# Order of the ScalarE and VectorE work at the head of the feed-forward stages

## Chip, cores and metric

The kernel runs on one core of one Trainium2 chip. A core has five engines that run at once: TensorE (PE in the rows; its weight loads are PEld), VectorE (DVE), ScalarE (ACT), GpSimd (POOL) and SyncE (SP), which here issues most transfers. Each engine takes its own instructions strictly in the order in which they are written, and engines wait for each other by semaphores. The metric is the device time of one execution, in microseconds (us), lower is better.

## The reference, cut to what matters

The model works on 256 tokens of width 1024. There are two blocks of two layers. In the first block, each layer is a feed-forward stage, a mixer (neighbourhood attention and a Fourier mix) and a second feed-forward stage. In the second block each layer is another mixer and one feed-forward stage. That makes six feed-forward stages, and all of the change lies in them, but for one transfer:

```
def rms_norm(x, g):
    y = xf * lax.rsqrt(jnp.mean(xf * xf, axis=-1, keepdims=True) + RMS_EPS)
    return (y * g).astype(x.dtype)

def swiglu(x, w_in, w_out):        # w_in: 1024 x 5632, w_out: 2816 x 1024
    g, u = jnp.split(x @ w_in, 2, axis=-1)
    return (jax.nn.silu(g) * u) @ w_out
```

All values are float32. The kernel reaches that accuracy by splitting each operand into a high and a low part and adding three products of them.

## The kernel before

**Units of weight.** Weights come from memory as units of 128x2048 values. Each unit is copied to a rounded high part by ScalarE (`whi`, line 1108, the cast) and its low part is the difference, computed by VectorE (`wlo`, line 1643). TensorE then runs three products for each pair of tiles (lines 2271 to 2273). There are three slots for the split units and three for raw ones. Every split on VectorE has to wait for its cast, and every cast for TensorE to be done with the slot.

**A feed-forward stage.** It has 42 units, numbered 0 to 41. Units 0 and 1 make the first block of gate and up columns, 2 and 3 the second ("plain" blocks). Then come three groups (`i` = 0, 1, 2). A group has one plain block of two units (`qa`, `qb`; 5 and 7 in group 0) and seven "sum" units (4, 8, 6, 9, 11, 13, 15 in group 0), which compute a pair of column blocks with seven products of half blocks in place of eight: the weights of a sum unit can be sums of two raw halves (`first_sum`, `second_sum`, `third_sum`, lines 1658, 1665, 1669), and the other operand is one of four "forms" of the normed input. The down units multiply the activations by the output weights.

**The forms.** `joined_operand` (line 1705) adds the high and low part of the transposed input; `form(0)` to `form(3)` (line 1713) are differences and sums of its quarters, `form_hi_part` (ScalarE, line 1170) and `form_lo_part` (VectorE, line 1717) split them. They are wanted first by sum unit 8, well into group 0.

**The activations.** When a block of TensorE is done, ScalarE computes `silu` of the gate half (line 1139) and VectorE the `product` with the up half (line 1690). Both scale by `rstd`, the inverse root of the row means. It is computed by GpSimd (`norm`, lines 811 and 813: add epsilon, then a power), from the row sums of ScalarE. TensorE then transposes the activations (`turn`, line 2392). In the second plain block TensorE waits once in this way: after unit 2 it transposes the products of block 0, `turn(acc[2], act, 0, 2)`, for which `product(0, 1)` has to be done. In group 0 it waits for block 1, in the line `pe.wait_ge(s.act_ready, ...)` and in `turn(acc[3], act, 0, 4)`.

**Start of a stage.** `begin` (or `begin_first` in the first stage of the program, whose input comes from memory) splits units 1 and 2 and the transposed input, and ScalarE makes the row sums. In the stages that follow ScalarE and VectorE go on with unit 3 and the forms, and wait for `rstd` only ahead of the first `silu` and the first `product`.

The order of all of this is written out by hand in the functions `ffn` of each engine.

Of the kernel before, what the change touches and what calls it, by code (L numbers as in the profile page):

```python
# [351 lines left out]
def build(nc, a, out):  # L352

    with ExitStack() as ctx:
# [209 lines left out]
        def _(sp):  # L564
# [31 lines left out]
            def ffn(w_in, w_out, l, rnd, f, beside={}):  # L596
# [65 lines left out]
                for i in range(GROUPS):  # L662
# [23 lines left out]
            for l in range(DEPTH):  # L686
# [10 lines left out]

                def second_tables():
                    sp.dma_start(consts_b[:, 0:CB_COLS], a["consts_b"]).then_inc(s.consts_b_landed, 16)
# [44 lines left out]
                for n in range(2):  # L744
                    block_units("mix_w_o", l, D, 0, n * BANK, BANK, 20 + 2 * n, rm)
                ffn("ffn2_w_in", "ffn2_w_out", l, r2, 2 * l + 1,
                    {14: next_gain} if l == 0 else {14: next_gains, 25: second_tables})
# [265 lines left out]
        def _(act_e):  # L1013
# [22 lines left out]
            def begin(rnd, n, o):  # L1036
# [6 lines left out]
                squares(n, 1)  # L1043

# [20 lines left out]
            def begin_first(rnd, n, o):  # L1065
# [31 lines left out]
                half_refill(0, rnd + 1, 1)  # L1097

            def ffn(rnd, f, n, o):
# [78 lines left out]
                if f > 0:  # L1178
                    loaded_hi(3)
                act_e.wait_ge(s.rstd_ready, 2 * n + 2)  # L1180
                silu(0, 0)
                silu(0, 1)
                form_hi_part(0)
                form_hi_part(1)
                form_hi_part(2)
                for i in range(GROUPS):
# [11 lines left out]
                    if i == 0:  # L1198
                        form_hi_part(3)
# [8 lines left out]
                    if i == 0:  # L1208
                        loaded_hi(DOWN_UNITS[0])
                        silu(2, 1)  # L1210
                        second_product(0)
                        summed_hi(0, 4)
# [6 lines left out]
                    else:  # L1219
                        silu(2 + i, 1)  # L1220
                        summed_hi(i, 4)
                        second_product(i)
                        loaded_hi(DOWN_UNITS[3 * i])
# [19 lines left out]
            def mixer_a(l):  # L1243
                rnd, r, o = mixa_stage(l)
                begin(rnd, r, o)
                act_e.wait_ge(s.rstd_ready, 2 * r + 2)
# [292 lines left out]
        def _(v):  # L1539
# [49 lines left out]
            def begin_first(rnd, n, o):  # L1589
# [29 lines left out]
                for h in range(2):  # L1619
                    half_refill(0, rnd + 1, h)  # L1620

            def begin(rnd, n, o, gain):
# [8 lines left out]
                if not gain:  # L1631
                    refill(2, rnd)

            def ffn(rnd, f, n, o, factor, start=False, next_gain=None):
# [85 lines left out]
                if start:  # L1720
                    v.wait_ge(s.rstd_ready, 2 * n + 2)
                    product(0, 0)
                    product(0, 1)
                    joined_operand()
                    form(0)
                    form(1)
                    form(2)
                    first_sum(0)
                else:
                    joined_operand()  # L1730
                    form(0)
                    form(1)
                    loaded_lo(3)
                    v.wait_ge(s.rstd_ready, 2 * n + 2)
                    product(0, 0)
                    product(0, 1)
                    form_lo_part(0)
                    form(2)
                    form_lo_part(1)
# [1184 lines left out]
```

## Time and profile before

| quantity | value |
|---|---|
| median of 3 runs | 1582.46 us (1582.24 to 1582.72) |
| profiled execution, device time | 1582.46 us |
| its span, first to last instruction | 1580.6 us |
| around the span | 1.9 us |
| TensorE busy | 1565.3 us, 99% of the span |
| VectorE, ScalarE, GpSimd busy | 1231.4, 918.5, 215.8 us |
| mean granted TensorE clock | 0.999 |

"Busy" of TensorE overlaps: a product that takes 0.39 us starts 0.227 us after the one before it, so idle time shows only where a wait is longer than the overlap. How much TensorE lost at a place is best read from the starts of its instructions.

### The profile page before, as it was taken

The numbers are of one execution on the slowest core, as the hardware profiler recorded it, in microseconds if no ns is written. First come the engines' busy times: TensorE is split into PE (matmuls) and PEld (weight loads), VectorE is DVE, ScalarE is ACT, GpSimd is POOL, SyncE is SP. The second block draws the span as 40 slices with busy tenths as digits, with TensorE's granted clock in tenths as the row PEclk, the third lists the DMA queues.
The fourth block names the chain that finished last, engine by engine and source line by source line (L and its number), as shares of the span: only waits on it lengthen the run. The fifth ranks groups of instructions, "written<-read, shape, count | busy, mean of one in ns | idle before, by whom it ended". The sixth has DMA issues, their size and how long they took to land.

```text
span 1580.6 us, 18701 instructions
## 1 busy us (share of the span) xinstructions
PE 1565.3 (99%) x7346; PEld 1296.4 (82%) x7346; DVE 1231.4 (78%) x1109; ACT 918.5 (58%) x1036; POOL 215.8 (14%) x271
## 2 busy tenths in 40 slices
PE   8999999999999999999999999999999999999998
PEld 6888888888888888888888888788888888888886
DVE  7878756678887988875677888777888777798785
ACT  6565555646555556555565665566556556665654
POOL 1132012011000113210201000131200002110000
PEclk9999999999999999999999999999999999999999
DMA  9978665558685678866556877661777665287762
GB/s 306 281 215 235 224 211 161 186 186 259 212 259 160 225 236 225 232 213 213 164 169 194 259 238 240 166 197 55 253 236 218 213 196 167 90 264 233 223 187 83
DMA packets 182415, 327.28 MB, mean 207 GB/s; under 512 B 13029, under 2 KB 77945, under 8 KB 182329
## 3 DMA queue, kind: packets, MB, share of 16 engines
q1 hardware_dynamic: 169064, 300.66, 57.0%
q0 software_dynamic: 12960, 24.94, 8.8%
q8 instruction: 58, 0.95, 0.3%
q10 hardware_dynamic: 304, 0.50, 0.1%
q14 instruction: 29, 0.23, 0.0%
HBM read 322.88 MB, written 2.88 MB: 206 GB/s over the span
## 4 chain that ended last, share of the span: by engine, by line
PE 90%; DMA 4%; DVE 2%; ACT 1%; issue 1%; POOL 1%; SPq 0%; POOLq 0%; DVEq 0%; ACTq 0%
PE pg L2271 19%; PE pg L2273 19%; PE pg L2272 19%; PE acc L2271 9%; PE acc L2273 9%; PE acc L2272 9%; DMA raw<-in_ffn_w_in 3%; PE pg L2392 1%; DVE wlo L1643 1%; PE pg L2284 1%; ACT whi L1108 1%; DMA raw<-in_w_in 1%; PE acc L2572 0%; PE acc L2554 0%; PE acc L2701 0%
## 5 line engine op out<-in xcount | busy, mean ns | idle before, releaser
L2271 PE MATMUL pg<-whi,xTh 128*128 128x512 f32 (+1 forms) x1096 | 436.5, 398 | 4.5 <-DVE wlo L1643 4.4
L2273 PE MATMUL pg<-whi,xTl 128*128 128x512 f32 (+1 forms) x1096 | 426.6, 389 | 0.0
L2272 PE MATMUL pg<-wlo,xTh 128*128 128x512 f32 (+1 forms) x1096 | 425.9, 389 | 0.0
L1643 DVE TENSOR_TENSOR wlo<-raw,whi 128x2048 fp32r<-128x2048 f32 x143 | 327.3, 2289 | 65.3 <-ACT whi L1108 64.7
L1108 ACT ACTIVATE whi<-raw 128x2048 fp32r<-128x2048 f32 x143 | 273.9, 1915 | 141.6 <-PE pg L2273 61.9
L1643 DVE TENSOR_TENSOR wlo<-work,whi 128x2048 fp32r<-128x2048 f32 x90 | 209.5, 2329 | 86.2 <-ACT whi L1108 86.0
L1108 ACT ACTIVATE whi<-work 128x2048 fp32r<-128x2048 f32 x90 | 172.6, 1918 | 131.5 <-PE pg L2273 56.8
L2271 PEld LDWEIGHTS pg<-whi,xTh 128*128 128x128 f32 x1096 | 206.2, 188 | 48.7 <-DVE wlo L1643 4.2
L1543 DVE TENSOR_TENSOR wlo<-raw,whi 128x2048 fp32r<-128x2048 f32 (+1 forms) x87 | 198.6, 2282 | 59.4 <-ACT whi L1020 59.1
L2273 PEld LDWEIGHTS pg<-whi,xTl 128*128 128x128 f32 x1096 | 205.9, 188 | 42.5
L2272 PEld LDWEIGHTS pg<-wlo,xTh 128*128 128x128 f32 x1096 | 206.3, 188 | 40.3 <-issue 1.0
L2271 PE MATMUL acc<-whi,bTh 128*128 128x512 f32 (+1 forms) x572 | 225.7, 395 | 0.0
L2273 PE MATMUL acc<-whi,bTl 128*128 128x512 f32 (+1 forms) x572 | 222.6, 389 | 0.0
L2272 PE MATMUL acc<-wlo,bTh 128*128 128x512 f32 (+1 forms) x572 | 222.1, 388 | 0.0
L1020 ACT ACTIVATE whi<-raw 128x2048 fp32r<-128x2048 f32 (+1 forms) x87 | 164.9, 1898 | 71.2 <-PE acc L2273 46.0
L2273 PEld LDWEIGHTS acc<-whi,bTl 128*128 128x128 f32 x572 | 107.4, 188 | 22.7
L2272 PEld LDWEIGHTS acc<-wlo,bTh 128*128 128x128 f32 x572 | 107.6, 188 | 21.0
L2271 PEld LDWEIGHTS acc<-whi,bTh 128*128 128x128 f32 x572 | 107.5, 188 | 21.2
L2271 PE MATMUL pg<-whi,bTh 128*128 128x512 f32 (+1 forms) x178 | 71.3, 401 | 1.8 <-DVE wlo L1643 1.8
L2273 PE MATMUL pg<-whi,bTl 128*128 128x512 f32 (+1 forms) x178 | 69.3, 390 | 0.0
L2272 PE MATMUL pg<-wlo,bTh 128*128 128x512 f32 (+1 forms) x178 | 69.1, 388 | 0.0
L811 POOL TENSOR_TENSOR ms<-ss,eps 128x1 f32<-128x1 f32 x16 | 19.1, 1197 | 348.0 <-ACT work L1027 348.0
(277 smaller groups left out, 1947.2 us busy)
## 6 DMA issues: line engine op xcount, KB each, us to landing
raw<-in_ffn_w_in SPq DMA_DIRECT2D x124, 512.0 KB, 5.3
raw<-in_ffn_w_out SPq DMA_DIRECT2D x88, 512.0 KB, 4.5
raw<-in_mix_w_in SPq DMA_DIRECT2D x64, 512.0 KB, 4.5
raw<-in_w_gate_up SPq DMA_DIRECT2D x64, 512.0 KB, 4.9
work<-in_ffn_w_in SPq DMA_DIRECT2D x48, 512.0 KB, 6.8
raw<-in_w_down SPq DMA_DIRECT2D x44, 512.0 KB, 4.3
work<-in_ffn_w_in POOLq DMA_DIRECT2D x24, 512.0 KB, 7.0
raw<-in_w_in SPq DMA_DIRECT2D x24, 512.0 KB, 4.9
```

Of the source, the lines that this page charges most:

```text
L811: pool.tensor_tensor(sums, mean, eps[:, 0:n], ALU.add).then_inc(ms_sem, 1)
L1020: act_e.activation(whi[:, slot, 0:cols], raw[:, slot, 0:cols], ACT.Copy).then_inc(s.w_hi_ready, 1)
L1108: act_e.activation(whi[:, u % SLOTS, :], source, ACT.Copy).then_inc(s.w_hi_ready, 1)
L1543: v.tensor_tensor(wlo[:, slot, 0:cols], raw[:, slot, 0:cols], f32(whi[:, slot, 0:cols]), ALU.subtract)\
L1643: v.tensor_tensor(wlo[:, u % SLOTS, :], source, f32(whi[:, u % SLOTS, :]), ALU.subtract).then_inc(s.w_lo_ready, 1)
L2271: pe.matmul(dst, xh, wh, start=first and i == 0, stop=False, skip_group_check=onto)
L2272: pe.matmul(dst, xh, wl, start=False, stop=False, skip_group_check=onto)
L2273: mm = pe.matmul(dst, xl, wh, start=False, stop=last and i == len(pairs) - 1, skip_group_check=onto)
L2284: tr = pe.transpose(pg[b][t][:, c * P:(c + 1) * P], xn[:, t, at:at + P], ident[:, :])
L2392: tr = pe.transpose(bank[:, c * T + t * P:c * T + (t + 1) * P], source[:, t, at + c * P:at + (c + 1) * P], ident[:, :])
```

## The change

Five edits, all in the order of instructions; none is added or removed but waits.

1. The wait for `rstd` moves to the end of `begin` and `begin_first`, on ScalarE and VectorE, so ahead of unit 3 and of the joined operand. (The first mixer had that wait right behind `begin` already; for it nothing changes.)
2. In stages two to six, the forms come ahead of unit 3 and of the second half of the product of block 0. On both engines all four forms are now done before the groups begin, except the last low part.
3. Within group 0 VectorE makes the second sum ahead of unit 5, puts both products of block 1 behind unit 5, and the third sum ahead of unit 9. In every group the second product (and `silu`) of the plain block moves behind the split of sum unit `m` = 4.
4. TensorE waits for both products of block 1 before the plain block of group 0, and in groups 1 and 2 makes one of two transposes in the middle of a down unit.
5. SyncE issues the upper up block of group 0 ahead of unit 5, and the table `consts_b` in the fourth stage at unit 14 in place of 25.

```diff
@@ SyncE, ffn, per group
-                    if i:
-                        up_block(i, 1, up_k1)
+                    up_block(i, 1, up_k1)
                     plain(2 + i, 0)
                     gate_block(i, 1)
-                    if i == 0:
-                        up_block(i, 1, up_k1)
...
@@ ScalarE, begin and begin_first; VectorE likewise with v.wait_ge
                 squares(n, 1)
+                act_e.wait_ge(s.rstd_ready, 2 * n + 2)
...
@@ ScalarE, ffn
-                if f > 0:
+                if f == 0:
+                    silu(0, 0)
+                    silu(0, 1)
+                    form_hi_part(0)
+                    form_hi_part(1)
+                    form_hi_part(2)
+                else:
+                    form_hi_part(0)
+                    silu(0, 0)
+                    form_hi_part(1)
+                    form_hi_part(2)
                     loaded_hi(3)
-                act_e.wait_ge(s.rstd_ready, 2 * n + 2)
-                silu(0, 0)
-                silu(0, 1)
-                form_hi_part(0)
-                form_hi_part(1)
-                form_hi_part(2)
+                    silu(0, 1)
+                form_hi_part(3)
...
@@ VectorE, ffn
+                joined_operand()
+                form(0)
+                form(1)
+                form_lo_part(0)
+                if not start:
+                    product(0, 0)
+                form(2)
+                form_lo_part(1)
+                form_lo_part(2)
+                form(3)
+                if not start:
                     loaded_lo(3)
-                    v.wait_ge(s.rstd_ready, 2 * n + 2)
-                    product(0, 0)
                     product(0, 1)
-                    form_lo_part(0)
-                    form(2)
-                    form_lo_part(1)
-                    first_sum(0)
+                first_sum(0)
...
@@ TensorE, ffn, group 0 and groups 1, 2
-                        pe.wait_ge(s.act_ready, ACTS * f + 3)
+                        pe.wait_ge(s.act_ready, ACTS * f + 4)
...
                         turn_first(i - 1, True)
-                        turn_first(i - 1, False)
...
-                        down(3 * i)
+                        down(3 * i, lambda: turn_first(i - 1, False))
```

**VectorE, head of the second feed-forward stage.** Line numbers shift by one in the changed file. The rows before, from `form(0)`, `form(1)` to the first split of group 0:

```order
L1713 TENSOR_TENSOR xn<-xn 128x4x128 [waits form_sum] x2
L1643 TENSOR_TENSOR wlo<-raw,whi 128x2048 [waits w_hi_ready]
L1690 SCALAR_TENSOR_TENSOR work<-pg,rstd,work 128x256 [waits silu_ready,rstd_ready]
L1690 SCALAR_TENSOR_TENSOR work<-pg,rstd,work 128x256 [waits silu_ready]
L1717 TENSOR_TENSOR bTl<-xn,bTh 128x512 [waits form_hi]
L1713 TENSOR_TENSOR xn<-xn 128x4x128 [waits form_sum]
L1717 TENSOR_TENSOR bTl<-xn,bTh 128x512 [waits form_hi]
L1658 TENSOR_TENSOR work<-raw,work 128x2048 [waits raw_landed1,chunk_landed0]
L1643 TENSOR_TENSOR wlo<-raw,whi 128x2048 [waits w_hi_ready]
```

And the rows now, over the same stretch:

```order
L1714 TENSOR_TENSOR xn<-xn 128x4x128 [waits form_sum] x2
L1718 TENSOR_TENSOR bTl<-xn,bTh 128x512 [waits form_hi]
L1691 SCALAR_TENSOR_TENSOR work<-pg,rstd,work 128x256 [waits silu_ready]
L1714 TENSOR_TENSOR xn<-xn 128x4x128 [waits form_sum]
L1718 TENSOR_TENSOR bTl<-xn,bTh 128x512 [waits form_hi]
L1718 TENSOR_TENSOR form_parts<-xn,form_parts 128x512 [waits form_hi]
L1714 TENSOR_TENSOR xn<-xn 128x4x128 [waits form_sum]
L1644 TENSOR_TENSOR wlo<-raw,whi 128x2048 [waits w_hi_ready]
L1691 SCALAR_TENSOR_TENSOR work<-pg,rstd,work 128x256 [waits silu_ready]
L1659 TENSOR_TENSOR work<-raw,work 128x2048 [waits raw_landed1,chunk_landed0]
L1644 TENSOR_TENSOR wlo<-raw,whi 128x2048 [waits w_hi_ready]
```

The second product of block 0 (the second L1690, now L1691) was fourth and is ninth; three low parts and two forms stand between the first two forms and it.

**VectorE, the same stage, from the split of unit 4 to that of unit 6.** Before:

```order
L1643 TENSOR_TENSOR wlo<-raw,whi 128x2048 [waits w_hi_ready]
L1697 TENSOR_TENSOR bTl<-acc,bTh 128x512 [waits actT_hi]
L1690 SCALAR_TENSOR_TENSOR work<-pg,rstd,work 128x256 [waits silu_ready]
L1643 TENSOR_TENSOR wlo<-raw,whi 128x2048 [waits w_hi_ready]
L1690 SCALAR_TENSOR_TENSOR work<-pg,rstd,work 128x256 [waits silu_ready]
L1713 TENSOR_TENSOR xn<-xn 128x4x128 [waits form_sum]
L1717 TENSOR_TENSOR form_parts<-xn,form_parts 128x512 [waits form_hi]
L1643 TENSOR_TENSOR wlo<-raw,whi 128x2048 [waits w_hi_ready]
```

Now:

```order
L1644 TENSOR_TENSOR wlo<-raw,whi 128x2048 [waits w_hi_ready]
L1666 TENSOR_TENSOR work<-work 128x2048 [waits w_sum_ready,chunk_landed1]
L1698 TENSOR_TENSOR bTl<-acc,bTh 128x512 [waits actT_hi]
L1644 TENSOR_TENSOR wlo<-raw,whi 128x2048 [waits w_hi_ready]
L1691 SCALAR_TENSOR_TENSOR work<-pg,rstd,work 128x256 [waits silu_ready] x2
L1718 TENSOR_TENSOR form_parts<-xn,form_parts 128x512 [waits form_hi]
```

The second sum (L1666) stands between units 4 and 5, and both products of block 1 behind unit 5.

**ScalarE, head of the second feed-forward stage.** Line numbers are four lower in the changed file. The rows before:

```order
L1108 ACTIVATE whi<-raw 128x2048 [waits unit_done,raw_landed0]
L1139 ACT_TABLE_LOAD [waits ffn_t0_done]
L1139 ACTIVATE work<-pg,rstd 128x256 [waits rstd_ready]
L1139 ACTIVATE work<-pg,rstd 128x256 [waits unit_done]
L1170 ACTIVATE bTh<-xn 128x512 [waits form_sum] x2
```

And now:

```order
L1166 ACTIVATE bTh<-xn 128x512 [waits form_sum,rstd_ready]
L1135 ACT_TABLE_LOAD
L1135 ACTIVATE work<-pg,rstd 128x256 [waits ffn_t0_done]
L1166 ACTIVATE bTh<-xn 128x512 [waits form_sum]
L1166 ACTIVATE form_parts<-xn 128x512 [waits form_sum]
L1104 ACTIVATE whi<-raw 128x2048 [waits unit_done,raw_landed0]
L1135 ACTIVATE work<-pg,rstd 128x256 [waits unit_done]
```

The load of the table for `silu` and the first `silu` are now behind the high part of form 0, and the cast of unit 3 and the second `silu` behind those of forms 1 and 2.

## Rows read from the trace of the kernel before

**Rows 1.** The profile's page: busy time of the engines, chain that ended last.
```profile
PE 1565.3 (99%) x7346; PEld 1296.4 (82%) x7346; DVE 1231.4 (78%) x1109; ACT 918.5 (58%) x1036; POOL 215.8 (14%) x271
PE 90%; DMA 4%; DVE 2%; ACT 1%; issue 1%; POOL 1%; SPq 0%; POOLq 0%; DVEq 0%; ACTq 0%
```

**Rows 2.** Waits of PE and PEld: waiter, waited for, us in total, times, longest.
```profile
PE pg L2271 <- DVE wlo L1643: 6.2, 5, 1.8
...
PEld pg L2271 <- ACT held L1166: 2.3, 6, 0.4
```

**Rows 3.** Timeline of PE, second and third stage: start us, us, instruction.
```profile
359.62 0.60 PE L2392 MATMUL acc<-ident,work 128*128 128x128 f32 x4
359.97 0.47 PE L2271 MATMUL pg<-whi,xTh 128*128 128x512 f32 x1
...
368.24 0.39 PE L2271 MATMUL pg<-whi,xTh 128*128 128x512 f32 x1
...
539.30 0.60 PE L2392 MATMUL acc<-ident,work 128*128 128x128 f32 x4
```

**Rows 4.** Timeline of GpSimd: the row scales, second stage and first mixer.
```profile
349.26 1.86 POOL L811 TENSOR_TENSOR ms<-ss,eps 128x1 f32<-128x1 f32 x1 [3.72 <-ACT work L1027]
351.19 2.49 POOL L813 TENSOR_TENSOR rstd<-ms,neghalf 128x1 f32<-128x1 f32 x1
...
201.26 0.55 POOL L813 TENSOR_TENSOR rstd<-ms,neghalf 128x1 f32<-128x1 f32 x1
```

**Rows 5.** Timeline of VectorE, head of the second stage.
```profile
348.79 2.28 DVE L1543 TENSOR_TENSOR wlo<-raw,whi 128x2048 fp32r<-128x2048 f32 x1
350.98 2.29 DVE L1705 TENSOR_TENSOR xn<-xTh,xTl 128x2048 f32<-128x2048 f32 x1
353.31 1.29 DVE L1713 TENSOR_TENSOR xn<-xn 128x512 f32<-128x512 f32 x2
...
356.72 0.87 DVE L1690 SCALAR_TENSOR_TENSOR work<-pg,rstd,work 128x256 f32<-128x256 f32 x2
357.50 0.68 DVE L1717 TENSOR_TENSOR bTl<-xn,bTh 128x512 fp32r<-128x512 f32 x1
...
359.31 2.28 DVE L1658 TENSOR_TENSOR work<-raw,work 128x2048 f32<-128x2048 f32 x1
361.51 2.28 DVE L1643 TENSOR_TENSOR wlo<-raw,whi 128x2048 fp32r<-128x2048 f32 x1
```

**Rows 6.** Groups of ScalarE by line; count, busy us, mean ns.
```profile
L1139 ACT ACT_TABLE_LOAD x4 | 5.1, 1283 | 0.1
```

**Rows 7.** Timeline of ScalarE, head of the second stage.
```profile
354.95 0.84 ACT L1139 ACTIVATE work<-pg,rstd 128x256 f32<-128x256 f32 x2
355.68 1.15 ACT L1170 ACTIVATE bTh<-xn 128x512 fp32r<-128x512 f32 x2
...
359.36 1.90 ACT L1108 ACTIVATE whi<-raw 128x2048 fp32r<-128x2048 f32 x1
```

**Rows 8.** Timeline of VectorE in the first stage.
```profile
23.20 2.28 DVE L1705 TENSOR_TENSOR xn<-xTh,xTl 128x2048 f32<-128x2048 f32 x1
...
28.49 2.29 DVE L1658 TENSOR_TENSOR work<-raw,work 128x2048 f32<-128x2048 f32 x1 [1.08 <-DMA raw<-in_ffn_w_in]
30.70 2.28 DVE L1643 TENSOR_TENSOR wlo<-raw,whi 128x2048 fp32r<-128x2048 f32 x1
```

**Rows 9.** Timeline of ScalarE in the first stage: casts of units 4 and 5.
```profile
28.42 1.92 ACT L1108 ACTIVATE whi<-raw 128x2048 fp32r<-128x2048 f32 x1 [0.35 <-DMA raw<-in_ffn_w_in]
...
31.97 1.92 ACT L1108 ACTIVATE whi<-raw 128x2048 fp32r<-128x2048 f32 x1 [1.15 <-DMA raw<-in_ffn_w_in]
```

**Rows 10.** Timeline of PE in the first stage: products of units 4 and 5.
```profile
33.04 0.50 PE L2271 MATMUL pg<-whi,xTh 128*128 128x512 f32 x1 [1.78 <-DVE wlo L1643]
...
37.52 0.47 PE L2271 MATMUL pg<-whi,xTh 128*128 128x512 f32 x1 [1.47 <-DVE wlo L1643]
```

**Rows 11.** Timeline of PE: its first four products of 512 columns.
```profile
2.01 2.08 PE L2334 MATMUL acc<-bTl 128*128 128x512 f32 x4 [2.01 <-DVE bTl L2254]
```

More of the change, by code:

```diff
@@ L1097, in begin_first @@
                 half_refill(0, rnd + 1, 1)
+                act_e.wait_ge(s.rstd_ready, 2 * n + 2)
             def ffn(rnd, f, n, o):
@@ L1210, in ffn @@
                         silu(2, 1)
+                        summed_hi(0, 4)
                         second_product(0)
-                        summed_hi(0, 4)
                         loaded_hi(DOWN_UNITS[1])
@@ L1219, in ffn @@
                     else:
-                        silu(2 + i, 1)
                         summed_hi(i, 4)
                         second_product(i)
+                        silu(2 + i, 1)
                         loaded_hi(DOWN_UNITS[3 * i])
@@ L1620, in begin_first @@
                     half_refill(0, rnd + 1, h)
+                v.wait_ge(s.rstd_ready, 2 * n + 2)
             def begin(rnd, n, o, gain):
@@ L1632, in begin @@
                     refill(2, rnd)
+                v.wait_ge(s.rstd_ready, 2 * n + 2)
             def ffn(rnd, f, n, o, factor, start=False, next_gain=None):
@@ L1743, in ffn @@
                     loaded_lo(SUM_UNITS[i][0])
+                    second_sum(i)
                     if i == 0:
-                        if start:
-                            form_lo_part(0)
-                            form_lo_part(1)
                         product_lo(0)
+                    else:
+                        pair_product(i - 1, 0)
+                    loaded_lo(qa)
+                    if i == 0:
                         product(1, 0)
-                        loaded_lo(qa)
                         product(1, 1)
-                        form(3)
-                        form_lo_part(2)
-                        loaded_lo(SUM_UNITS[0][2])
                         form_lo_part(3)
-                        loaded_lo(qb)
-                        product_lo(1)
-                        second_sum(0)
-                        summed_lo(0, 1)
-                        summed_lo(0, 3)
+                    loaded_lo(SUM_UNITS[i][2])
+                    if i:
+                        pair_product(i - 1, 1)
+                    loaded_lo(qb)
+                    if i == 0:
+                        product_lo(1)
+                    summed_lo(i, 1)
+                    third_sum(i)
+                    summed_lo(i, 3)
+                    product(2 + i, 0)
+                    if i == 0:
                         loaded_lo(DOWN_UNITS[0])
-                        third_sum(0)
-                        product(2, 0)
                         product(2, 1)
@@ L1774, in ffn @@
                     else:
-                        second_sum(i)
-                        pair_product(i - 1, 0)
-                        loaded_lo(qa)
-                        loaded_lo(SUM_UNITS[i][2])
-                        pair_product(i - 1, 1)
-                        loaded_lo(qb)
-                        summed_lo(i, 1)
-                        third_sum(i)
-                        summed_lo(i, 3)
-                        product(2 + i, 0)
+                        summed_lo(i, 4)
                         product(2 + i, 1)
-                        summed_lo(i, 4)
                         loaded_lo(DOWN_UNITS[3 * i])
```

18 lines of the change are left out of this document (1 added, 17 removed).

## The prediction

> **What bounds the kernel now.** I read the page first, then the waits of TensorE, then the timelines of each engine at the head of a feed-forward stage, since that is where the instructions move. The page shows TensorE busy for 99% of the span, and 90% of the chain that ended last is its own work [rows 1]. So the kernel can lose much by a new wait of TensorE and win little by removing one. The list of waits says how little: five waits for a low part of weights, 6.2 us in total, and six for the held copy, at most 0.4 us each [rows 2]. No wait of TensorE is longer than 2.0 us, and the head of stages two to six shows none at all. It has slack there instead. In the second stage TensorE transposes the products of block 0 at 359.62 [rows 3], and the second of them ends at 356.72 + 0.87 = 357.59 [rows 5], 2.0 us earlier. That slack is what the change spends.
>
> **Prices of one step.** VectorE overlaps its instructions a little. A 128x2048 operation starts 2.20 us after the one before it (359.31 to 361.51) and takes 2.28; a form or low part costs 0.60 and takes 0.68; a product costs 0.39 (0.87 for two, less 0.48) [rows 5]. On ScalarE a half `silu` costs 0.37 and takes 0.47, a high part of a form costs 0.52 and takes 0.63, a cast takes 1.9, and the table load that comes ahead of the first `silu` takes 1.28, in four stages of the six [rows 6, 7]. A form follows the joined operand by 0.04 (350.98 + 2.29 to 353.31), and I take 0.03 for a step from one engine to another.
>
> **When rstd is there.** VectorE now waits for it in front of the joined operand. Before, the power took 2.49 us and ended at 353.68, while VectorE ran the joined operand beside it; in the first mixer, where VectorE stands waiting for the same value, the same instruction took 0.55 [rows 4]. The add before it likewise ended when the split at 348.79 did (351.07) [rows 4, 5]. So with VectorE waiting I expect the power to run 351.19 to 351.74, and the new wait costs VectorE some 0.75 us, not the 2.6 that the old end would suggest. If the power stayed slow, 1.94 more; that end I keep for the range.
>
> **Stages two, four, five and six (with table load), in times of the second.** Joined operand 351.78 to 354.07; forms 0 and 1 from 354.11, done at 354.79 and 355.39. ScalarE: high part of form 0 354.82 to 355.45, table load to 356.75, `silu(0, 0)` to 357.24, high part of form 1 to 357.8. VectorE: low part 0 is long done, it waits for the `silu`, then `product(0, 0)` at 357.28, form 2 at 357.67 to 358.35, low part 1 at 358.27. ScalarE: high part of form 2 358.38 to 359.01, cast of unit 3 358.90 to 360.82. VectorE: low part 2 from 359.04, form 3 from 359.64, split of unit 3 from 360.85, and 2.20 later, at 363.05, `product(0, 1)`, done at 363.53. TensorE, which came for it at 359.62, starts its transposes at 363.58: 3.96 us lost. The wait is one chain of ping-pong between two engines that the old order did not have in front of this product, and nothing of TensorE's can run past it.
>
> A second wait follows. VectorE is now busy without a gap from 363.44: first sum 363.44, split of unit 4 365.64, second sum 367.84, low part of the turned activations 370.04, split of unit 5 370.64, products of block 1 372.84 and 373.23, done at 373.71. TensorE reaches the plain block of group 0 after the transposes (0.35) and 36 products, 8.62 us after the transposes' start (359.62 to 368.24) [rows 3], so at 372.20. It used to need one product of block 1 there and now needs both: 1.56 us lost, to 373.76. Together 5.5 us for such a stage, four times, 22.1 us. After that I find no further wait: in group 0 the third sum, made earlier, gives units 9 and 11 a lead of 2 us and more over TensorE, and unit 6 and 7 are split by 378.7, while TensorE wants them at 379.6 and later.
>
> **Stage three (no table load).** The same chain without the 1.28, and its origin is the same distance from the transposes (539.30) [rows 3]: the `silu` no longer holds the forms, since it is done 1.28 earlier, so the first wait is 3.96 - 1.2 = 2.7, the second the same 1.56. 4.3 us.
>
> **Stage one.** Here transfers bound the head, and TensorE already waits for units 4 and 5 (starts at 33.04 and 37.52, idle 1.78 and 1.47) [rows 10]. VectorE begins the joined operand at 23.20 [rows 8] as before. Now low part 0, form 2, low parts 1 and 2 and form 3 come ahead of the first sum: 26.9 + 5 x 0.60, with two short waits for ScalarE, so that the sum starts at 30.1 and not 28.49, and unit 4, whose cast is now behind the high part of form 3 (30.8 to 32.7 rather than 28.42), is split from 32.7 instead of 30.70 [rows 8, 9]. TensorE loses 2.0 us more at unit 4. Then the second sum (34.9), low part (37.1), split of unit 5 (37.7) and both products end at 40.7, where TensorE before went on at 37.52 [rows 10]. So it is 3.3 us late in all. The upper up block, 1 MB, now goes ahead of unit 5: the casts of units 4 and 5 were 3.55 us apart [rows 9], each ended by a landing, so unit 5 lands about 3.5 us later, at 35.5, and its cast ends at 37.4, just in front of VectorE's 37.7. If it took 5 us, another 1.2.
>
> **What I cost at nothing.** The moved `silu` and product of each plain block are read by a transposition four units of products later, some 11 us. The moved transposes of groups 1 and 2 are read after half a down unit and a sum unit, 24 products or 5.5 us, against a copy and a low part of 0.6 and 0.7; their number is the same (0, at most 0.3 either way). The held copy now has unit 11's third sum behind it: TensorE gains what it waited for it, at most the 2.3 us of rows 2; from the spacing of products there I take 0.14 each, 0.8 in all. The table `consts_b`, 1 MB, goes into a stretch with no weight issue for 11 us: nothing, or one landing of 3.5 us if it delays unit 16.
>
> **Sum.** 22.1 + 4.3 + 3.3 - 0.8 = 28.9 us. The profiled execution took 1582.46 us with 1.9 around its span, and it is the median of the runs shown, so the time is 1611.4.
>
> **Rivals.** *The clock falls.* Before, TensorE never stood still for more than 2.0 us once it ran, and the granted clock is 0.999 for the span. Now it stands still for 4 us four times. At its start it ran at the lower of its two levels, 1.2 GHz: its first products start about 0.42 us apart instead of 0.227 (four in 2.08 us, the last taking some 0.8) [rows 11] and this goes on to about 8 us, some 3 us lost. If each of the four long waits brought that back, 12 us more: 1623. For it speaks only that such a wait is twice the longest seen; against it that all the shorter ones left the clock alone. The Trainium skill has this as a rule (TensorE: Matmul & The Clock Gate, "HAM oscillation — how this bites in real kernels"): the clock is lowered again when TensorE idles between bursts of products. By it the time would be the 1623 of this rival. I give it 12%.
>
> *The power stays slow.* If what held GpSimd back is not VectorE's own work, rstd comes at 353.68 in five stages: 5 x 1.94 = 9.7 us more, 1621. The two durations of rows 4 speak against it. 6%.
>
> *The chain is shorter.* If ScalarE's table load starts while VectorE works on the joined operand (the row has no wait of its own), the forms are not held by it, and each of four stages loses 1.2 less: 1606.6. In this order the high part of form 0 stands in front of it, which speaks against. 10%.
>
> *Faster than before.* The point is `product(0, 1)`: as long as it ends before 359.6, TensorE loses nothing at the head, and what is left is the gain of the earlier transfer and sums, at best the five waits and six held copies, 6.2 + 2.3 us [rows 2], so 1574. It would need 4 us less on VectorE than the rows add up to, by an overlap that none of them shows. 3%. *No change:* waits at the head are given back because TensorE was going to wait later anyhow. But the waits that exist are 8.5 us in all. 2%.
>
> **How the numbers follow.** My forecast has 67%, with its own range 1606 to 1617 from the steps of 0.03, the landing of unit 5 and the held copies. The range that holds 8 in 10 reaches to the short chain and the slow power: 1603 to 1622. A change under 0.2%, 3 us, counts as none, about what this measurement can tell. Faster 3%, same 2%, slower 95%.
>
> **What would show it.** In the changed profile: four waits of TensorE of about 4 us in front of the transposes of line 2380, released by VectorE's line 1691, one of 2.7, and six of about 1.5 us or more at the plain block of group 0, released by the same line; the power in the second stage at 0.55 us; unit 4 of the first stage split 2 us later; the held copy gone from the waits. The forecast is wrong if TensorE's starts show no gap at the transposes, or if the products behind a gap are 0.42 us apart.

## The result, and the profile after

The changed kernel takes 1618.19 us (median of 4 runs, 1617.12 to 1618.63) against 1582.52 in the runs beside it: 1.0225 times as long, 95% interval 1.0207 to 1.0243. I had forecast 1611.4 with a range of 1603 to 1622, and 1606 to 1617 for the forecast's own mechanism; the result lies inside the first and outside the second. The profiled execution took 1619.29 us and spans 1617.2, which is 36.6 more than before; my sum was 28.9.

The page answers [rows 1]:

```profile
PE 1578.1 (98%) x7346; PEld 1303.0 (81%) x7346; DVE 1235.7 (76%) x1109; ACT 920.7 (57%) x1036; POOL 206.6 (13%) x271
PE 86%; DVE 4%; ACT 4%; issue 2%; DMA 2%; POOL 1%; SPq 0%; POOLq 0%; DVEq 0%; ACTq 0%
```

The list of TensorE's waits answers [rows 2] (waiter, waited for, us in total, times, longest):

```profile
PE acc L2380 <- DVE work L1691: 18.3, 5, 3.9
PE pg L2259 <- DVE wlo L1644: 6.5, 3, 3.8
PE pg L2259 <- ACT held L1162: 2.8, 11, 0.3
PE pg L2259 <- DVE work L1691: 2.5, 2, 1.3
```

The same numbers of instructions, and TensorE's own share of the chain that ended last is 86% where it was 90%. The first wait, five times for `product(0, 1)`, was forecast. Two lines were not. The second wait of each head should have stood there six times and stands twice. And the held copy, whose waits were to vanish, has eleven new ones.

The head of the second stage, then of the third, on TensorE [rows 3] (start, us, instruction, idle before):

```profile
362.57 0.39 PE L2261 MATMUL pg<-whi,xTl 128*128 128x512 f32 x1
366.86 1.11 PE L2380 MATMUL acc<-ident,work 128*128 128x128 f32 x4 [3.90 <-DVE work L1691]
367.62 0.78 PE L2259 MATMUL pg<-whi,xTh 128*128 128x512 f32 x1
...
368.62 0.63 PE L2261 MATMUL pg<-whi,xTl 128*128 128x512 f32 x1
369.05 0.63 PE L2259 MATMUL pg<-whi,xTh 128*128 128x512 f32 x1
...
376.64 0.39 PE L2261 MATMUL pg<-whi,xTl 128*128 128x512 f32 x1
377.05 0.50 PE L2259 MATMUL pg<-whi,xTh 128*128 128x512 f32 x1
...
551.79 0.66 PE L2380 MATMUL acc<-ident,work 128*128 128x128 f32 x4 [2.71 <-DVE work L1691]
...
561.98 0.50 PE L2259 MATMUL pg<-whi,xTh 128*128 128x512 f32 x1 [1.33 <-DVE work L1691]
```

Behind the wait of 3.9 us the products are 0.43 us apart (368.62 to 369.05), so the clock has fallen to its lower level; the block that should have waited 1.56 us waits 0.18 beyond its normal 0.23 (376.64 to 377.05). In stage three, where the wait is 2.71, the clock stays full and the second wait is there. The windows say it in numbers (us, PE, PEld, DVE, ACT, POOL busy with counts, granted clock, DMA share, GB/s):

```profile
367.00:370.00 3.00, 3.00 (x10) 2.57 (x11) 3.00 (x2) 1.99 (x2) 0.00 (x0) 0.55 0.80 236
...
551.00:554.00 3.00, 2.21 (x12) 1.91 (x13) 3.00 (x4) 2.20 (x3) 0.00 (x0) 1.00 0.45 119
```

The chain that makes `product(0, 1)` late, on GpSimd, ScalarE and VectorE, answers [rows 4, 5, 7]; times here stand 3.2 us later than in the prediction, since what came before is later by that much:

```profile
352.44 1.86 POOL L805 TENSOR_TENSOR ms<-ss,eps 128x1 f32<-128x1 f32 x1 [3.73 <-ACT work L1021]
354.38 0.55 POOL L807 TENSOR_TENSOR rstd<-ms,neghalf 128x1 f32<-128x1 f32 x1
...
354.96 2.29 DVE L1706 TENSOR_TENSOR xn<-xTh,xTl 128x2048 f32<-128x2048 f32 x1 [0.72 <-POOL rstd L807]
...
358.07 0.63 ACT L1166 ACTIVATE bTh<-xn 128x512 fp32r<-128x512 f32 x1 [5.71 <-DVE xn L1714]
358.73 1.28 ACT L1135 ACT_TABLE_LOAD   x1
360.02 0.48 ACT L1135 ACTIVATE work<-pg,rstd 128x256 f32<-128x256 f32 x1
...
360.53 0.48 DVE L1691 SCALAR_TENSOR_TENSOR work<-pg,rstd,work 128x256 f32<-128x256 f32 x1 [1.10 <-ACT work L1135]
...
364.12 2.29 DVE L1644 TENSOR_TENSOR wlo<-raw,whi 128x2048 fp32r<-128x2048 f32 x1 [0.51 <-ACT whi L1104]
366.32 0.48 DVE L1691 SCALAR_TENSOR_TENSOR work<-pg,rstd,work 128x256 f32<-128x256 f32 x1
```

Each step is where the forecast put it, to 0.2 us. In stage one the cast of unit 5, and TensorE's starts at units 4 and 5, answer [rows 9, 10]:

```profile
34.92 1.91 ACT L1104 ACTIVATE whi<-raw 128x2048 fp32r<-128x2048 f32 x1 [1.77 <-DMA raw<-in_ffn_w_in]
35.05 0.69 PE L2259 MATMUL pg<-whi,xTh 128*128 128x512 f32 x1 [3.78 <-DVE wlo L1644]
...
40.84 0.50 PE L2259 MATMUL pg<-whi,xTh 128*128 128x512 f32 x1 [1.19 <-DVE work L1691]
```

They stood at 31.97, 33.04 and 37.52. The new loss is at the moved transposes. First the change, then the same place before (group 1 of stage one):

```profile
107.52 0.60 PE L2380 MATMUL pg<-ident,work 128*128 128x128 f32 x4
107.71 2.29 DVE L1644 TENSOR_TENSOR wlo<-raw,whi 128x2048 fp32r<-128x2048 f32 x1 [0.82 <-ACT whi L1104]
107.72 0.60 ACT L1162 ACTIVATE held<-pg 128x512 f32<-128x512 f32 x1
...
108.37 0.50 PE L2259 MATMUL pg<-whi,bTh 128*128 128x512 f32 x1 [0.25 <-ACT held L1162]
```

```profile
104.38 1.03 PE L2392 MATMUL pg<-ident,work 128*128 128x128 f32 x8
104.57 0.60 ACT L1166 ACTIVATE held<-pg 128x512 f32<-128x512 f32 x1 [0.41 <-PE pg L2273]
...
105.23 0.49 PE L2271 MATMUL pg<-whi,bTh 128*128 128x512 f32 x1
```

The copy starts 0.20 us after the first transpose in both, and the next sum unit starts 0.85 us after that same transpose in both. Eight transposes fill that time; four leave it half empty, and the other four still have to run later. So the cost is the time of four transposes, 0.45 us, though each row of the list of waits shows 0.3 at most.

Where the 36.6 us went, read from the shift of TensorE's starts against before at each place:

| place | forecast | measured |
|---|---|---|
| stage one, head | 3.3 | 3.3 |
| stage two | 5.5 | 5.8 |
| stage three | 4.3 | 4.6 |
| stages four, five, six | 16.6 | 5.8 + 6.6 + 5.7 = 18.1 |
| moved transposes, eleven places of 0.45 to 0.5, one of 2.0 | 0 | 7.2 |
| held copy in group 0, six places | -0.8 | -1.3 |
| wait for a transfer at 133 us, mixers | 0 | -1.1 |
| sum | 28.9 | 36.6 |

### The profile page after: what moved, and what is told of

It reads as the page before. It is cut to its first block, busy times and chain, and to the rows that moved or that the text cites. A ratio compares the mean times of both kernels' runs of the same rounds, so it can differ in the third digit from the quotient of the medians.

```text
span 1617.2 us, 18701 instructions
## 1 busy us (share of the span) xinstructions
PE 1578.1 (98%) x7346; PEld 1303.0 (81%) x7346; DVE 1235.7 (76%) x1109; ACT 920.7 (57%) x1036; POOL 206.6 (13%) x271
## 4 chain that ended last, share of the span: by engine, by line
PE 86%; DVE 4%; ACT 4%; issue 2%; DMA 2%; POOL 1%; SPq 0%; POOLq 0%; DVEq 0%; ACTq 0%
PE pg L2259 18%; PE pg L2261 17%; PE pg L2260 17%; PE acc L2259 9%; PE acc L2261 9%; PE acc L2260 9%; PE pg L2272 1%; PE pg L2380 1%; ACT whi L1104 1%; DVE wlo L1644 1%; DMA raw<-in_ffn_w_in 1%; DVE xn L1706 1%; POOL ms L805 1%; DVE xn L1714 1%; ACT work L1021 1%
```

## The experiments

Each ratio is against the kernel before, run in the same series; its median was 1581.7 to 1583.0 us from series to series. Where a cost in us stands beside a ratio, it is worked out from the ratio.

**The moved transposes put back.**

```
                     if i:
                         turn_first(i - 1, True)
+                        turn_first(i - 1, False)
 ...
-                        down(3 * i, lambda: turn_first(i - 1, False))
+                        down(3 * i)
```

> The changed kernel with the two transpositions of groups 1 and 2 side by side again, in front of the sum unit that waits for the held copy. Theory A (the second transposition was the cover of the copy of the held bank; alone, the first leaves TensorE 0.45 us short, 12 times, and 2.0 us once where a wait for weights stands at the same place): about 6 to 7 us less than the changed kernel, 1611.5. Rival B (the eleven gaps of 0.49 us behind the transpositions are the price of switching between transpositions and products, which the place doesn't change): no difference, 1618.

Measured: 1615.37 us (1613.52 to 1616.94), 1.0208 of before (1.0192 to 1.0223). The profiled execution has a span of 1611.5, 5.7 us less than the changed kernel's. Eleven of the twelve gaps are gone from it. At the twelfth place, near 1015 us, the second four transposes now wait for the product that the change moved behind a split of VectorE:

```profile
1015.52 0.66 PE L2380 MATMUL pg<-ident,work 128*128 128x128 f32 x4 [2.53 <-DVE xn L1691]
```

The medians differ by 2.8 only, where theory A had 6 to 7. The other executions granted less clock (0.987 to 0.989, spans 1613.3 to 1615.1) than those of the changed kernel (0.991 to 0.994). So the gaps are shown, but this run doesn't give their price: the price comes from a kernel whose clock is full behind the gaps, below.

**Twelve idle products in the first wait of stages two to six** (and of stage one), so that TensorE doesn't stand still for 4 us. They are products whose results nobody reads, written to a bank that is free there:

```
+                if not alone[0]:
+                    fill(12)
                 turn(acc[2], act, 0, 2)
 ...
+                    if i == 0 and alone[0]:
+                        fill(12)
                     summed(i, 0, b_x, x_block(0, 0))
```

> The changed kernel with 12 idle products (2.7 us) put into each of the six long waits of TensorE at the heads, writing to a bank that is free there, so that the clock isn't lowered in stages one, two, four, five and six. Theory A (a lowered clock costs 1.7 us a stretch, but takes the place of the second wait of 1.5 us in the same stage): the second wait comes back and about 1.5 to 2.5 us are saved in all, 1616. Rival B (the lowered clock comes on top of the waits: six stretches of 3.4 us and one of 6.8): 10 us less, 1608.

**The second sum behind the split of unit 7, as before,** so that the products of block 1 come sooner and the second wait goes:

```
-                    second_sum(i)
+                    if i:
+                        second_sum(i)
 ...
                         product_lo(1)
+                        second_sum(0)
```

> The changed kernel with the second sum of group 0 behind unit 7 again, so that VectorE has both products of block 1 done 2.2 us earlier. Theory A: the second wait goes in stages one and three, where TensorE still had it (1.35 and 1.5 us), and hardly anything in the others, where the lowered clock had already hidden it: 3 us less, 1615. Rival B (VectorE's load is all that bounds the head): 6 x 1.5 = 9 us less, 1609.

**Both.**

> The changed kernel with both edits, the 12 idle products and the second sum late. Theory A: now nothing of the second wait and nothing of the clock is left, 1.5 us in each of six stages against the kernel with idle products alone, so 9 to 10 us less than the changed kernel, 1608: more than the sum of the two edits alone. Rival B (independent costs): the sum of what the two edits give alone.

Measured, all in one series, before being 1582.44:

| kernel | median us | ratio, interval | profiled span | clock there |
|---|---|---|---|---|
| idle products | 1616.56 | 1.0219 (1.0203 to 1.0234) | 1613.8 | 1.000 |
| sum late | 1617.02 | 1.0220 (1.0204 to 1.0235) | 1614.3 | 0.991 |
| both | 1606.80 | 1.0161 (1.0144 to 1.0178) | 1604.4 | 1.000 |

Each alone brings 1 to 2 us in the medians and both bring 11.4 (by the ratios 0.9, 0.8 and 10). In none of the three profiles does the clock fall at 1018 us, where it did in the changed kernel; that is 1.2 us of each profile's gain, at a place that neither edit touches. The second sum late by itself brings less than the 3 us expected: in its profile the clock falls in stage three as well, which loses 4.5 us against 4.6, and stays low longer in stages four and six, which lose 6.6 and 6.4 against 5.8 and 5.7. With the idle products alone the clock stays full and the second wait is back near its forecast size:

```profile
362.60 2.88 PE L2461 MATMUL acc<-xTh 128*128 128x512 f32 x12
366.66 0.66 PE L2380 MATMUL acc<-ident,work 128*128 128x128 f32 x4 [1.19 <-DVE work L1691]
...
376.85 0.50 PE L2259 MATMUL pg<-whi,xTh 128*128 128x512 f32 x1 [1.34 <-DVE work L1691]
```

With both, the list of waits has the 1.2 us that twelve products leave of the 4.0 in front of the transposes, and of the second wait only the one of stage one, 1.8 us; in stages two to six there is none:

```profile
PE acc L2382 <- DVE work L1691: 4.7, 4, 1.2
PE pg L2261 <- DVE wlo L1644: 3.3, 2, 2.2
...
PE pg L2261 <- DVE work L1691: 1.8, 1, 1.8
```

So the low clock and the second wait stand in for each other: TensorE may run slowly for as long as VectorE is late anyway. Taking away one shows the other.

**The old heads of stages two to six.** VectorE does both products of block 0 behind unit 3, as before; ScalarE both `silu` first:

```
                 joined_operand()
                 form(0)
                 form(1)
+                if not start:
+                    loaded_lo(3)
+                    product(0, 0)
+                    product(0, 1)
                 form_lo_part(0)
-                if not start:
-                    product(0, 0)
                 form(2)
 ...
-                if not start:
-                    loaded_lo(3)
-                    product(0, 1)
```

> The changed kernel, with the old order of the heads of stages two to six given back on VectorE and ScalarE (both products of block 0 side by side after the third sum of the joined operand; SiLU 0 and 1 side by side ahead of the four forms). Stage one, the moved transposes and the early waits for rstd stay as changed. Theory A (order decides): product (0,1) again ends before TensorE wants it, so the first wait of about 4.0 us goes in five stages; but VectorE still does two more forms and the first sum behind it, so the products of block 1 end some 3.4 us after TensorE's plain block of group 0 wants them: one wait of 3 to 3.5 us for each stage in place of 4.0 + 1.5 or its stand-in, a low clock. Time 1607 to 1611 us, the changed kernel being at 1618. Rival B (the early wait for rstd costs the heads their time): 1616 to 1619.

Measured: 1617.55 us (1615.14 to 1619.91), 1.0218 (1.0204 to 1.0232). By the time alone, rival B. The profile says otherwise:

```profile
369.66 0.50 PE L2259 MATMUL pg<-whi,xTh 128*128 128x512 f32 x1 [0.76 <-DVE wlo L1645]
...
375.44 0.50 PE L2259 MATMUL pg<-whi,xTh 128*128 128x512 f32 x1 [2.77 <-DVE work L1692]
```

The first wait is gone in all five stages, and two others, at unit 4 and at the block of group 0, take its place as expected: together 4.1 us by the starts, where I had put 3 to 3.5. Five times 4.1 and the other rows of the table above give 28.6 us over before, so about 1611. The 6 us between that and the measured time had to be something else.

**The same, with twelve idle products in the wait of 2.8 us.**

```
                     if i == 0:
+                        if not alone[0]:
+                            fill(12)
                         pe.wait_ge(s.act_ready, ACTS * f + 4)
```

> The kernel of the run with the old order in the heads of stages two to six (1617.5 us, where I had expected at most 1611), with twelve idle products of TensorE (2.7 us, into a free bank) put into each of the five waits of 2.9 us ahead of the block of group 0. Theory A: what was missing there is TensorE's clock, which falls behind those waits in most executions and has no second wait to hide it: with the clock kept full the gaps alone are left, 5 x 3.85 and 3.3 in the heads, 7 at the moved transposes, less 2: 1609 to 1612 us. Rival B: the idle products change nothing, since the missing time has another cause: 1616 to 1619.

Measured: 1609.90 us (1608.58 to 1610.87), 1.0173 (1.0157 to 1.0188). That is theory A: products whose results nobody reads make the kernel 7 us faster. None of the five waits with idle products in it is followed by the lower clock. In the profile without them the clock was low behind two of the five waits, for some 3.4 us each, and the other executions of it granted less (0.989 to 0.992 against 0.995).

**Only the early wait for rstd, on the kernel before.**

```
                 half_refill(0, rnd + 1, 1)
+                act_e.wait_ge(s.rstd_ready, 2 * n + 2)
 ...
-                act_e.wait_ge(s.rstd_ready, 2 * n + 2)
                 silu(0, 0)
```

(and likewise on VectorE)

> The kernel before, with one edit of the change alone: both engines wait for rstd at the end of the stage's beginning, ahead of the third sum of the joined operand and of the loaded lo part, in place of just ahead of the first SiLU and product. Theory A: VectorE then stands still while GpSimd raises to the power, which takes 0.55 us instead of 2.49, so the wait ends about 1.9 us sooner than it did; the chain to product (0,1) moves by under 1 us, and TensorE had 2 us of other work in hand: 1582 to 1583, a change of 0 +- 0.5 us. Rival B: the two forms that used to run while rstd was made now come after it, 1.5 to 2 us later in six stages: 1588 to 1594.

Measured: 1583.18 us (1582.44 to 1584.24), 1.0002 (0.9993 to 1.0011). No cost, theory A.

**Only the moved transposes, on the kernel before.** The reverse of the first diff.

> The kernel before, with one edit of the change alone: in groups 1 and 2 of each stage the second four transposes of a pair of activations stand behind the first products of the down block, in place of ahead of them. Theory A (the eight transposes were the cover of ScalarE's copy of the held bank, and four are too few): a gap of 0.45 to 0.5 us at eleven of the twelve places, and at the twelfth, where TensorE already waits 2 us for VectorE, up to the same: +5 to +7 us, 1587.5 to 1589.5, with the clock full. Rival B (what I had predicted): nothing, 1582.5 to 1584.

Measured: 1588.99 us (1587.06 to 1589.49), 1.0034 (1.0022 to 1.0047), which is 5.4 us; the profiled span is 4.7 longer. All twelve gaps are there, by the starts 0.45 to 0.5 us each, and none of them is followed by a low clock; less the 0.9 us of the wait at 133 us, which is gone here too, they make up the 4.7. Eleven are the rows of the held copy, the twelfth is the 2.2 of the first row, 1.8 before:

```profile
PE pg L2271 <- DVE wlo L1643: 4.5, 3, 2.2
PE pg L2271 <- ACT held L1166: 2.8, 11, 0.3
```

**All of the change but the heads.**

```
-                pe.wait_ge(s.act_ready, ACTS * f + 4)
+                pe.wait_ge(s.act_ready, ACTS * f + 3)
```

and the order of VectorE and ScalarE as before, up to `summed_lo(0, 1)`.

> The changed kernel with the heads of all six stages put back as they were before (order of products, SiLUs, forms, lo parts and first and second sums of group 0, and TensorE's wait for one product of block 1 instead of two); all other edits stay: rstd waited for early, the moved transposes, SiLU 1 and product 1 of a block one place later in groups 1 and 2, the third sum and second product of group 0, SyncE's order, the loads of the constants. Theory A: only the moved transposes cost (+5 to +7 us) and the two reorderings of group 0 pay (-0.9): 1587 to 1589, and the changed kernel's other 30 us are the order in the heads. Rival B (something else of the change costs as well, in the other groups or on SyncE): above 1591.

Measured: 1590.71 us (1590.16 to 1591.81), 1.0055 (1.0041 to 1.0069), so 8.7 us over before and 27 below the changed kernel. In stages two to six nothing of the heads' loss is left: the shift of TensorE's starts is the same ahead of and behind each head, to 0.2 us. That the heads cost most is shown. But the time is 1.7 us above the upper bound of theory A and 0.3 below that of rival B, so neither holds as written. TensorE's starts put 4.2 us into stage one:

```profile
34.99 1.91 ACT L1104 ACTIVATE whi<-raw 128x2048 fp32r<-128x2048 f32 x1 [3.93 <-DMA raw<-in_ffn_w_in]
...
40.13 0.47 PE L2262 MATMUL pg<-whi,xTh 128*128 128x512 f32 x1 [3.83 <-DVE wlo L1639]
```

The cast of unit 5 stood at 31.97 before [rows 9] and waits here for its transfer to 34.99: SyncE now loads 1 MB ahead of it.

**Only that order of the loads, on the kernel before.**

```
-                    if i:
-                        up_block(i, 1, up_k1)
+                    up_block(i, 1, up_k1)
                     plain(2 + i, 0)
                     gate_block(i, 1)
-                    if i == 0:
-                        up_block(i, 1, up_k1)
```

> The kernel before, with one edit of the change alone: in group 0 of each stage SyncE loads the upper up block (1 MB) ahead of the plain and gate blocks, as in groups 1 and 2. The run with everything but the heads of the change was 8.7 us slower than before where I had expected 5 to 7, and its profile shows 4.1 us of that in stage one, where the load of unit 5 ended ScalarE's wait at 34.99 instead of 31.97. Theory A: the order of the loads makes this by itself: TensorE's wait ahead of unit 5 grows from 1.5 to about 4 us in stage one, stages two to six have the transfers early enough to hide it: +3.5 to +4.5 us, 1585.5 to 1587 (0.8 less where the later transfer at 133 us no longer waits). Rival B: it needs the other edits as well (the early wait for rstd or the moved first loads): within 1 us of before.

Measured: 1586.64 us (1585.89 to 1587.97), 1.0025 (1.0015 to 1.0036), 4.0 us: theory A. The span is 3.3 longer: 3.7 us come in at one place and 0.4 are given back later. Of the 3.7, 2.3 are the longer wait and 1.4 the products behind it, which stand 0.43 us apart:

```profile
34.67 1.92 ACT L1105 ACTIVATE whi<-raw 128x2048 fp32r<-128x2048 f32 x1 [3.96 <-DMA raw<-in_ffn_w_in]
...
39.81 0.77 PE L2268 MATMUL pg<-whi,xTh 128*128 128x512 f32 x1 [3.84 <-DVE wlo L1640]
```

**A faster version.** Two edits on the kernel before: the two reorderings of group 0 that paid, and GpSimd's product of the gain vectors one group earlier.

```
-            pool.wait_ge(s.gain_m_landed, 16 * (DEPTH + 1))
-            pool.wait_ge(s.gain_a_landed, 16 * DEPTH)
-            pool.tensor_tensor(gain_a[:, :], gain_a[:, :], gain_m[:, :], ALU.mult).then_inc(s.gain_folded, 1)
 ...
                         summed_lo(0, 1)
+                        third_sum(0)
                         summed_lo(0, 3)
+                        product(2, 0)
                         loaded_lo(DOWN_UNITS[0])
-                        third_sum(0)
-                        product(2, 0)
 ...
+                        summed_hi(0, 4)
                         second_product(0)
-                        summed_hi(0, 4)
 ...
                     added_block("ffn2_w_in", l, r2, i)
+                    if l == 1 and i == 1:
+                        pool.wait_ge(s.w_lo_ready, unit(0, r2) + DOWN_UNITS[4] + 4)
+                        pool.wait_ge(s.gain_m_landed, 16 * (DEPTH + 1))
+                        pool.wait_ge(s.gain_a_landed, 16 * DEPTH)
+                        pool.tensor_tensor(gain_a[:, :], gain_a[:, :], gain_m[:, :], ALU.mult).then_inc(s.gain_folded, 1)
```

> The kernel before, with two edits meant to make it faster: (1) the two of the change that paid, the third sum of weights of group 0 one place earlier and ScalarE's hi part of that sum ahead of its second product, which took away six waits of 0.14 us; (2) GpSimd's product of the two gain vectors of stage four (3.4 us, beside which one VectorE subtraction took 5.7 us in place of 2.3 and TensorE waited 2.0 us) made one group earlier, where VectorE stood idle for 2.5 us. Theory A: -0.9 and -2.0, together 1579.5 to 1580. Rival B: the lock goes with the operation and delays VectorE as much where it now stands: only the -0.9, 1581.3 to 1582. Where VectorE's later wlo is the one on which TensorE waits: no change.

Measured: 1579.54 us (1578.73 to 1580.98), 0.9979 (0.9970 to 0.9987), 3.3 us faster than before. Before, with the two engines on each other:

```profile
989.91 5.68 DVE L1643 TENSOR_TENSOR wlo<-work,whi 128x2048 fp32r<-128x2048 f32 x1 [0.86 <-ACT whi L1108]
990.04 3.38 POOL L904 TENSOR_TENSOR gain_a<-gain_a,gain_m 128x1024 f32<-128x1024 f32 x1
...
995.73 0.47 PE L2271 MATMUL pg<-whi,bTh 128*128 128x512 f32 x1 [1.77 <-DVE wlo L1643]
```

And with the product moved into VectorE's idle time:

```profile
952.63 2.40 POOL L906 TENSOR_TENSOR gain_a<-gain_a,gain_m 128x1024 f32<-128x1024 f32 x1 [10.26 <-DVE wlo L1645]
...
955.69 2.29 DVE L1645 TENSOR_TENSOR wlo<-work,whi 128x2048 fp32r<-128x2048 f32 x1 [2.54 <-ACT whi L1110]
...
989.22 2.29 DVE L1645 TENSOR_TENSOR wlo<-work,whi 128x2048 fp32r<-128x2048 f32 x1 [0.86 <-ACT whi L1110]
```

VectorE's split takes 2.29 us again and TensorE's wait is gone: its starts move by 2.0 us at that place, and by 0.2 to 0.27 in each group 0. The Trainium skill has the cause as a rule (SBUF — State Buffer, "SBUF: two separate sides"): a GpSimd operation that reads SBUF and a VectorE operation with two SBUF inputs take turns at a shared pair of ports, each held for a whole instruction. The trace agrees: 5.68 is the 2.29 of the split and the 3.38 of the product. Why the product itself took 3.38 there and 2.40 where VectorE was idle, no run shows.

**The same, with seven idle products in the wait of stage one.**

```
+                    if i == 0 and alone[0]:
+                        fill(7)
                     summed(i, 0, b_x, x_block(0, 0))
```

> The faster version (third sum of group 0 earlier, product of the gain vectors where VectorE was idle; 1579.5 us) with seven idle products of TensorE (1.6 us) in the wait of 2.1 us of stage one, behind which the granted clock was low for 2 us in the last profile. Theory A: the clock stays full there, -0.6 to -1.0 us, 1578.5 to 1579. Rival B: the products of stage one end no sooner (what is late there is VectorE's, as the wait behind it says) and the low clock was hidden: 1579.5 +- 0.3.

Measured: 1578.00 us (1577.74 to 1578.76), 0.9976 (0.9967 to 0.9986). The low clock of stage one is gone, and the ratio can't be told from the 0.9979 of the version without. Behind stage one's head TensorE's starts are no earlier in this profile than in the other (0.4 and 0.3 us behind the kernel before), so there the low clock had been hidden in the next wait, as rival B has it. Theory A isn't borne out.

## Why the prediction was right, and where it was wrong

The direction and most of the 36.6 us came by the way that was forecast. That the time fell into the range is in part luck: the moved transposes cost 7.2 us that the sum had at nothing, and the range reached up to 1622 for a slow power, which did not come. The prediction also named signs of being wrong, and one of them is there: the products behind a gap are 0.43 us apart. By that sign the forecast, in which the clock stays full, is wrong about the clock; the falling clock had been a rival at 12%.

**The chain to `product(0, 1)`: right.** Its steps came out within 0.2 us, the wait in front of the transposes 4.06 us by the starts against 3.96, and 2.87 against 2.7 in stage three. The table load came at 358.73, right behind the high part of form 0, so the rival of the shorter chain is out. Putting the heads back takes away 27 us in the medians.

**The price of rstd: right.** The power takes 0.55 us in all stages where VectorE stands waiting, and 2.49 beside the joined operand [rows 4]. VectorE waits 0.72 us against 0.75 expected, and the early wait alone costs nothing (1.0002). The rival of the slow power is out.

**The second wait: right in size, wrong as a term of its own.** It is 1.5 to 1.6 us in stage three and where idle products keep the clock full. In the four stages with the longer wait the clock fell, TensorE lost 1.0 to 2.2 us to it, and most of that was time that the second wait would have cost: 5.8, 5.8, 6.6 and 5.7 us for a stage against 5.5. So the rival of the falling clock was right that the clock falls and wrong in the price. I had taken 3 us each from the start of the program, put on top of both waits; what shows is 0.2 to 1.1. The clock fell in stage one too, behind a wait of 3.8 us that my own numbers contained (1.78 and 2.0 more) and that I had not counted as a long one.

**Stage one: right by 0.1 us, in part by luck, with both ends just meeting.** Unit 5 landed at 34.92 (35.5 forecast) and its cast was done 0.9 us before VectorE came to it. The prediction named this landing; that the order of the loads by itself costs 4.0 us, more than the 3.3 that the whole stage loses, it did not. With the loads in the new order and VectorE in its old one (all but the heads) stage one still loses 4.2. So VectorE's order, to which the prediction gave the whole loss, is not needed for it; no run has the reverse, VectorE's new order with the old one of the loads, so how much of the 3.3 it would make alone stays open.

**The moved transposes: wrong.** This is the step that failed. Under "What I cost at nothing" I asked when their results are read and found 5.5 us of room. That was the wrong question: I should have asked what they covered. TensorE wrote eight transposes while ScalarE copied the held bank, and with four the next sum unit, which writes into that bank, is reached too early: 0.45 to 0.5 us twelve times. At the place near 1014 us, where TensorE waited 2.0 us for VectorE already, the wait grew to 2.46, the clock fell behind it, and 1.6 us more went. On the kernel before it costs 5.4 us (1.0034), in the changed one 7.2 by the trace. It is nearly all of the 7.7 us that the profiled execution took beyond my sum; the heads are 2.1 over, the transfer at 133 us, the mixers and the held copy 1.6 under.

**The held copy in group 0: right in kind, small in size.** -1.3 us against -0.8.

## What to carry to other kernels

Before an instruction of the busiest engine is moved, ask not only who reads its result but what runs on other engines while it runs: small work between two products can be the only cover of a copy. Waits that are longer than any before can't be priced one by one, since a fallen clock hides in the next wait; to see either, take away both. And where one engine is slow for no reason of its own, look at what another reads at the same moment.

## What the runs showed of the hardware

- In the trace of the changed kernel, idle times of TensorE of 3.8 to 4.1 us (stages one, two, four, five and six) were each followed by a stretch at 1.2 GHz in which products stand 0.43 us apart, 2.4 to 4.9 us long. Shorter ones were not of one kind. In stage one, idle times of 1.80 and 1.90 us did it (moved transposes alone; faster version), and 1.70 to 2.03 us did not in four other traces, that of before among them. In stage three, 2.71 us did it with the second sum late and not in the changed kernel. At 1017 us of the changed kernel 2.22 us of idle time (2.46 by the starts) did it, and the same 2.22 not in the kernel with the moved transposes alone. The pairs of some 1 and 3 us in the old heads did it in two of five stages. So in these traces the length of the last idle time doesn't settle it.
- Twelve products without use, placed in such waits, kept the clock full behind every one of them (granted clock 1.000 over two profiles), and they made the kernel with the old heads 7 us faster.
- GpSimd's power of 128x1 took 0.55 us with VectorE idle and 2.49 beside a 2.29 us addition of two SBUF operands; the other way, VectorE's split took 5.68 us beside a GpSimd product of 3.38.
- The kernels with the long waits had a granted clock of 0.987 to 0.995 (transposes put back; old heads), another from one execution to the next, and their times differ by 3.4 and 4.8 us. The kernel before stayed at 0.998 and above in 53 runs; its times differ by 1.3 to 3.4 us within a series.
